# Transposing the rotated queries and keys of a hybrid decoder layer by DMA instead of on TensorE

**Profiler page.** The page is one execution under the profiler, slowest core; times in us unless marked ns, Lnnn a source line. Parts: engine busy times, 40 slices in busy tenths (PEclk is TensorE's granted clock), DMA queues, the critical chain, the costliest instruction groups (busy, mean ns, idle before and its releaser), DMA issues.

```text
span 775.2 us, 13734 instructions; the slowest of 8 cores (768.0 to 775.2 us)
## 1 busy us (share of the span) xinstructions
PE 628.7 (81%) x4180; PEld 311.6 (40%) x4180; DVE 546.9 (71%) x1376; ACT 328.7 (42%) x525; POOL 286.9 (37%) x188
## 2 busy tenths in 40 slices
PE   0165574499899999998998989599999999998962
PEld 0021331244444544454444444254444544454431
DVE  0001452478788898889888548588788898888887
ACT  0040224135544654453356344446544654454431
POOL 3001011054344454444456015244354444444442
PEclk9998798699999999999999779799999999999987
DMA  8999998569663332234525658773172223323231
GB/s 154 188 179 172 195 268 97 66 186 187 98 214 75 76 104 76 78 103 130 184 79 176 197 172 167 91 195 95 47 206 77 84 78 76 76 83 95 69 90 55
DMA packets 67091, 97.60 MB, mean 126 GB/s; under 512 B 43689, under 2 KB 49065, under 8 KB 64443
## 3 DMA queue, kind: packets, MB, share of 16 engines
q1 hardware_dynamic: 60219, 81.52, 41.0%
q0 software_dynamic: 6800, 15.21, 13.0%
HBM read 79.54 MB, written 24.38 MB: 134 GB/s over the span
## 4 chain that ended last, share of the span: by engine, by line
PE 48%; DMA 14%; DVE 13%; another core or an unknown queue 9%; issue 7%; SPq 2%; POOL 2%; ACT 2%; DVEq 1%; POOLq 0%; ACTq 0%
PE ps L308 26%; PE ps L344 9%; PE ps L325 6%; DMA gbc<-g 5%; DMA xt<-wout 3%; POOL qkr L1023 2%; DMA mixT<-mixed 2%; PE ps L332 2%; DVE rA L762 1%; PE ps L370 1%; DMA srs<-xT_s 1%; DVE Sst L937 1%; DVE rc L799 1%; DMA tabt<-tabs 1%
## 5 line engine op out<-in xcount | busy, mean ns | idle before, releaser
L344 PE MATMUL ps<-wog,mixT 128*128 128x512 bf16 x528 | 123.8, 389 | 10.4 <-DVE g L951 6.7
L1023 POOL TENSOR_TENSOR qkr<-rA,rB 128x1024 bf16<-128x1024 f32 x33 | 83.1, 2520 | 105.4 <-DVE rB L770 105.4
L1010 POOL TENSOR_TENSOR scr<-scr,smalls_s 128x1 f32<-128x1 f32 x33 | 45.6, 1382 | 179.4 <-DVE scr L829 177.2
L1004 POOL TENSOR_TENSOR ot<-ot,lnb_bc 128x1024 f32<-128x1024 f32 x32 | 75.6, 2361 | 92.4 <-ACT ot L654 61.9
L308 PE MATMUL ps<-wsb_ga,hT 128*128 128x512 bf16 x264 | 71.0, 418 | 25.0 <-DVE ot L809 22.4
L640 ACT ACTIVATE tg<-ps 128x1024 f32<-128x1024 f32 x33 | 33.8, 1024 | 117.9 <-PE ps L308 117.9
L344 PEld LDWEIGHTS ps<-wog,mixT 128*128 128x128 bf16 x528 | 52.2, 100 | 75.6 <-issue 16.8
L809 DVE TENSOR_TENSOR ot<-ps,gbc 128x1024 f32<-128x1024 f32 x32 | 39.2, 1224 | 56.2 <-DMA gbc<-g 30.0
L325 PE MATMUL ps<-hT,wsb_q 128*128 128x512 bf16 x256 | 64.4, 399 | 7.4 <-ACT hT L595 6.6
L308 PE MATMUL ps<-wsb_vr,hT 128*128 128x512 bf16 x264 | 66.1, 395 | 4.6 <-DMA wsb_vr<-w_vr 4.6
L308 PE MATMUL ps<-wsb_gr,hT 128*128 128x512 bf16 x264 | 64.5, 388 | 4.0 <-DMA wsb_gr<-w_gr 4.0
(11 more groups left out here) (141 smaller groups left out, 1102.9 us busy)
## 6 DMA issues: line engine op xcount, KB each, us to landing
xT_s<-xT SPq DMA_DIRECT2D x8, 2048.0 KB, 10.8
xt<-xp SPq DMA_DIRECT2D x32, 512.0 KB, 4.7
yp<-ot SPq DMA_DIRECT2D x31, 512.0 KB, 2.7
tabt<-tabs SPq DMA_DIRECT2D x33, 128.0 KB, 4.4
wog<-wada POOLq DMA_DIRECT2D x2, 1024.0 KB, 18.5
sld<-wada POOLq DMA_DIRECT2D x2, 1024.0 KB, 44.6
cch<-wada POOLq DMA_DIRECT2D x2, 1024.0 KB, 51.3
sld<-srT SPq DMA_DIRECT2D x8, 256.0 KB, 4.8
```

The source lines that it names most:

```text
L344: ins = e.matmul(bank(2 + nh), mixT[:, kc, :], wog[:, kc, nh * 512:(nh + 1) * 512], start=kc == 0, stop=kc == 7)
L1004: e.tensor_tensor(o, o, lnb_bc[:], ALU.add).then_inc(p_yout, 1)
L1010: e.tensor_tensor(rsl, vpl, smalls[:, 16:17], ALU.pow).then_inc(p_rsl, 1)
L1023: e.tensor_tensor(qkr[:].rearrange("p h d -> p (h d)"), rA[:], rB[:], ALU.add).then_inc(p_qk, 1)
```

**Timings so far.**

| | before |
|---|---|
| median of 3 runs | 782.95 us (776.75 to 803.48) |
| profiled execution | 776.74 us, span 775.2 us on its slowest core |
| TensorE busy | 628.7 us, 81% |
| VectorE busy | 546.9 us, 71% |
| ScalarE busy | 328.7 us, 42% |
| GpSimd busy | 286.9 us, 37% |
| hardware DMA queue | 60219 packets, 81.52 MB, 41.0% of 16 engines |
| granted TensorE clock, mean of a core | 0.935 to 0.951 |
| end of the chain of waits | TensorE 48%, DMA 14%, VectorE 13% |

**Computes.**

```python
def _front(x, c, w_ada, b_ada, w_in):
    shift, scale, gate = split(silu(c) @ w_ada + b_ada, 3)
    h = x * (1 + scale) + shift
    return split(h @ w_in, (q_a, k_a, v_a, g_a, q_r, k_r, v_r, g_r)), gate

# group A: causal attention in a window of 128, 8 query heads, 2 key heads of 64, learned sinks
# group B, per chunk of 128 rows and per head (4 heads of 128):
q_r = rotary(q_r, pos);  k_r = rotary(k_r, pos) * 128 ** -0.5
s = (q_r @ k_r.T) * dmat
o_r = s @ v_r + (q_r @ S) * q_decay
S = gamma ** 128 * S + (k_r * k_decay).T @ v_r

mixed = concat(o_a * silu(g_a), groupnorm(o_r) * gn_w * silu(g_r))
out = layernorm(alpha * x + gate * (mixed @ w_out)) * ln_w + ln_b
```

**Patch.** For each unit but the first, the transposes of qkr on TensorE and the copy from PSUM on ScalarE go away, and SyncE issues one transposing DMA from qkr to qkrT, in its order after the store of the output rows of u - 2 and before the transpose of mixed. It waits for the rotated heads and for the last reader of qkrT in unit u. The first unit keeps the old way. The score matrix and the next rotation wait for the DMA's semaphore. Three kinds of waits of TensorE for the rotation's products are added where the transposes used to imply them.

```diff
--- before.py
+++ after.py
@@ -268,8 +268,8 @@
     def sems(names):
         return [sem(n) for n in names.split()]
 
-    d_c0, d_bc, d_c1, d_c2, d_ln, d_xl, d_kc, d_vc, d_out, d_kf, d_vf, d_sp, d_gbc, d_c3, d_mt = sems(
-        "d_c0 d_bc d_c1 d_c2 d_ln d_xl d_kc d_vc d_out d_kf d_vf d_sp d_gbc d_c3 d_mt")
+    d_c0, d_bc, d_c1, d_c2, d_ln, d_xl, d_kc, d_vc, d_out, d_kf, d_vf, d_sp, d_gbc, d_c3, d_mt, d_qt = sems(
+        "d_c0 d_bc d_c1 d_c2 d_ln d_xl d_kc d_vc d_out d_kf d_vf d_sp d_gbc d_c3 d_mt d_qt")
     d_wa = [sem("d_wa%d" % k) for k in range(6)]
     d_wi = {k: sem("d_wi_" + k) for k in wsb}
     d_wo = [sem("d_wo%d" % k) for k in range(5)]
@@ -353,8 +353,10 @@
             out_half(1).then_inc(t_y, 1)
 
         def score_matrix(u):
-            e.wait_ge(a_qkrT, at(u))
-            if u > 0:
+            if u == 0:
+                e.wait_ge(a_qkrT, 1)
+            else:
+                e.wait_ge(d_qt, 16 * u)
                 e.wait_ge(v_gc, u)
             for h in range(4):
                 ins = e.matmul(bank(6, h * 128, (h + 1) * 128), qkrT[:, 4 + h, :], qkrT[:, h, :], start=True, stop=True)
@@ -437,6 +439,7 @@
         e.wait_ge(d_c1, 80)
         qk_transposes(0)
         e.wait_ge(d_wi["va"], 16)
+        e.wait_ge(v_rot, 1)
         project(0, 1, "va", t_zva)
 
         for u in range(U + 1):
@@ -455,6 +458,7 @@
                     e.wait_ge(v_mixA, u)
                 scores(u, "c", t_Sc)
                 if nxt:
+                    e.wait_ge(v_rot, at(u))
                     project(u + 1, 0, "qr", None)
                 e.wait_ge(v_P, at(u))
                 if n > 0:
@@ -490,13 +494,13 @@
                     attend(u, n)
                 if nxt:
                     chunk_in_seven(u, 0)
-                    qk_transposes(u + 1)
                     if u > 0:
                         e.wait_ge(v_gy, u)
                     project(u + 1, 2, "ga", None)
                     project(u + 1, 3, "gr", t_zg)
                     chunk_in_four(u)
                     chunk_in_seven(u, 2)
+                    e.wait_ge(v_rot, at(u + 1))
                     project(u + 1, 1, "va", t_zva)
             elif live:
                 score_matrix(u)
@@ -697,7 +702,6 @@
                 if nxt:
                     if todo:
                         evacuate_T(*todo[0], 7)
-                    evacuate_qkrT(u + 1)
                     tanh_gates(u + 1)
                     for index, (g, c) in enumerate(todo[1:]):
                         evacuate_T(g, c, 4 if index == 0 else 7)
@@ -1018,7 +1021,9 @@
         def rotate_add(u):
             e.wait_ge(v_rot, at(u))
             if u > 0:
-                e.wait_ge(t_qkr, u)
+                e.wait_ge(t_qkr, 1)
+                if u > 1:
+                    e.wait_ge(d_qt, 16 * (u - 1))
                 e.wait_ge(p_ks, u)
             e.tensor_tensor(qkr[:].rearrange("p h d -> p (h d)"), rA[:], rB[:], ALU.add).then_inc(p_qk, 1)
 
@@ -1121,6 +1126,13 @@
                 e.wait_ge(v_gy, SM + 1)
                 src = g18[1:2, :].unsqueeze(1).broadcast_to([1, 128, D])
             e.dma_start(out=gbc[:], in_=src).then_inc(d_gbc, 16)
+
+        def turn_heads(u):
+            e.wait_ge(p_qk, at(u))
+            if u - 1 == SM:
+                e.wait_ge(t_us, 16)
+            e.wait_ge(t_u, u)
+            e.dma_start(out=qkrT[:], in_=qkr[:].rearrange("p h d -> p (h d)"), transpose=True).then_inc(d_qt, 16)
 
         def turn_mixed(u):
             e.wait_ge(v_mixA, at(u))
@@ -1179,6 +1191,7 @@
             elif u >= 2:
                 store_y(u - 2)
             if live and u != SM and u < U - 1:
+                turn_heads(u + 1)
                 turn_mixed(u)
             if u == SM:
                 load_gate(1)
```

**Effect.** Change in run time: +1.6%.

| | before | after |
|---|---|---|
| median | 781.62 us (6 runs) | 790.57 us (6 runs) |
| ratio after to before | | 1.0161, 95% interval 1.0121 to 1.0201 |
| span, median core of each die | 771.5 and 770.2 us | 785.4 and 786.2 us |
| TensorE busy | 628.7 us | 615.9 us |
| ScalarE busy | 328.7 us | 298.7 us |

A forecast was written before the change was run, and what follows sets the result against it. The prediction took TensorE and VectorE as nearly full where the change acts. From 782.95 us, minus 10 and 3, plus 2 and 1, it got about 773, leaned to 771 us, 8 in 10 between 755 and 789.

The forecast's parts named there:

- a gain of 13 us on TensorE: Transposes taken off TensorE: 10 us in about 20 tiles where it is full, 3 us in the other 12.
- 1 us behind the sample unit: After the sample tile the heads' transpose comes later than before, costing 1 us more.
- a lean of 2 us downwards: From about 773 us to 771 us, because the profiled execution was itself at 776.7 us.
- the price of late landings: In a few tiles without attention pieces, slack below 1 us, a load holding the queue delays the added DMA: 2 us.
- a load that holds the queue: A load delaying the transposing DMA, 13.7 us in the worst landing, would use up the short tiles' slack.
- The strongest way to the other side: Transpose queues behind input loads in most tiles: 2 us late in 12, 1 us elsewhere, about 814 us; over 2% slower 0.16.
- the term of 10 us: In about 20 of 32 tiles, where TensorE is full, removing the transposes shortens the tile by 0.5 us each.
- The 0.25 us for each tile without pieces: In the other 12 tiles, where TensorE waits for the rotated heads, a gain of 0.25 us each, 3 us.
- the wait for the rotated heads, 21.2 us: TensorE's wait in the 12 other tiles mostly changes its name, becoming the gate projection's wait for the gated output.
- The 1.0 us copy off ScalarE: Taking this copy off ScalarE, which is 42% busy, gives nothing.

**Why the prediction was wrong.**

The forecast was 771 us, 1.5% faster: a gain of 13 us on TensorE, against it 2 us for DMAs that land late and 1 us behind the sample unit, and a lean of 2 us downwards. The kernel became 1.6% slower (790.57 against 781.62 us).

**Main cause: two of the 32 new DMAs land far too late, since they are issued late or stand behind bulk transfers in SyncE's queue.** The start of unit 1 (taken as the start of VectorE's masking in it, median of eight cores) moved back by 11.9 us against unit 0, and that of unit 4 by 10.8 us against unit 3. With the heads of just these two units transposed by TensorE again and the other 30 by DMA, the kernel took 773.27 us, 0.9937 of the kernel before; with all of them by DMA it is 1.0161 of it.

- *Unit 1.* SyncE issues this DMA after a wait for the output weights, at 112 us, while the heads were ready near 98; it landed 8.4 us later, and TensorE waited 22.5 us. Issued at 98.8 us it still landed at 116.1, behind a 2 MB load that had been issued at 84.6 and landed at 114.8. Issued ahead of that load it landed at 109.5. This agrees with the Trainium skill, "DMA: Bandwidth & Descriptors", section "Queues, rings and completion order": each DMA engine takes the descriptors of a ring in the ring's order. That section also says that completion is not promised in this order. The traces fit both: these two changed places with their issue, but a 0.5 MB load issued 4.5 us behind the 2 MB load landed 0.4 us ahead of it (118.8 against 119.2 us).
- *Unit 4.* Two copies of 0.96 MB from HBM to HBM are issued 15 to 16 us ahead of it in the same queue; it took 17.2 us to land. With unit 1's DMA issued early and the copies left out it took 3.2 us, the lateness that unit 4 adds went from +10.9 to -0.4 us, and the kernel was 13.4 us shorter than with the early issue alone. With the copies in place and TensorE transposing unit 4's heads the added lateness was 0.0 us, so the copies alone aren't the loss either. Whether it is their place in the queue or their traffic, no run tells apart here.
- *Unit 2.* The longest landing, 21.1 us, cost nothing: it lies in a unit of 41 us. A late landing is paid only where the slack is shorter.

**The step that failed: the price of late landings, 2 us.** At units 1 and 4 alone it came to 22.7 us; the other units together gained about 8, and the last unit started 14.4 us late. The price was derived from one tile in the middle of the kernel, with 3.8 us of slack, and from the median landing of the other transposing DMA, 3.1 us. That is right for such tiles: the new DMA landed in 3.2 us as a median, and in units 19 to 32 the kernel with DMAs gained as much on the kernel before (4.4 us) as a kernel that leaves all these transposes out (3.9 us). What wasn't asked is what else the queue holds at the other 31 units. The kernel before already showed it. Its queue shows a wait for the weights up to 109 us and copies of nearly 2 MB at 170 us, and the longest landing of its own transposing DMA, the 13.7 us that the forecast put down to "a load that holds the queue", is the one behind these copies:

```profile
169.83 0.67 SPq L1172 DMA_DIRECT2D kold<-ckT  x1
170.54 6.66 SPq L1173 DMA_DIRECT2D vold<-cvN  x1
...
188.28 5.07 SPq L1130 DMA_TRANSPOSE mixT<-mixed  x1
```

Transposes on TensorE do not pass through that queue. The DMA of the output rows does, but it is needed later and made TensorE wait only once in the kernel before, 2.1 us; the heads are needed within some 6 us.

**The strongest way to the other side** (the new DMA queues behind the input loads, 1 to 2 us in most tiles) named the right mechanism, queueing behind bulk transfers, but in the wrong place: a little in most tiles, 814 us. In most tiles nothing was late; the 2 MB input loads, one in four tiles, landed in 9.5 us as a median, well ahead of the next heads.

**The gain was too large: 13 us forecast, 8.4 us measured** (interval 5.5 to 11.3) with the transposes left out altogether. Part of the gap is another late DMA: in that kernel unit 5 began 3.8 us later against unit 4 than before, because the output rows' own DMA landed late behind the two copies. The rest is the term of 10 us. TensorE's busy share of 18.00 in 18 us was read as "0.5 us less work shortens the tile by 0.5 us" in 20 tiles. But only 17 prompt tiles hold pieces of the attention projection. In nine of the eleven with two pieces the kernel after is 0.45 to 0.84 us shorter, 5.0 us in all; in the four with one piece the difference is 0.00 to 0.02 us, and the tile at 602 to 620 us, from which the forecast read the 18.00 us, is one of these. The 0.25 us for each tile without pieces held: nine of them gave 0.29 us on average. The end of the tile at 602 to 620 us, before and after, with VectorE's last operation of the old tile (`lnw_bc`) and first of the new (`Pr`):

```profile
617.63 0.39 PE L360 MATMUL ps<-qkrT 128*128 128x128 bf16 x4
...
617.89 1.27 DVE L835 SCALAR_TENSOR_TENSOR ot<-ot,scr,lnw_bc 128x1024 f32<-128x1024 f32 x1
...
619.08 0.68 DVE L870 TENSOR_TENSOR Pr<-ps,maskR_s 128x512 bf16<-128x512 f32 x1
```

```profile
635.88 0.39 PE L362 MATMUL ps<-qkrT 128*128 128x128 bf16 x4
...
636.58 1.28 DVE L838 SCALAR_TENSOR_TENSOR ot<-ot,scr,lnw_bc 128x1024 f32<-128x1024 f32 x1
...
637.78 0.68 DVE L873 TENSOR_TENSOR Pr<-ps,maskR_s 128x512 bf16<-128x512 f32 x1
```

Before, the mask starts 1.45 us after the scores do, and 1.90 us after. In both it starts as soon as VectorE is through with the row before. So the mask waits for VectorE, and the 0.45 us that TensorE saved became 0.45 us more between the scores and the mask. TensorE was busy and yet not what the tile waited for.

**Right in the main:** the wait for the rotated heads, 21.2 us, would mostly be taken over by the wait for the gated output. That one went from 22.4 us in 3 pieces to 37.7 in 13. Of the 15.3 us more, 8.4 are in short waits; the other 6.9 are in two long ones, at units 1 and 18, that were there before (14.6 and 7.2 us) and grew to 18.2 and 10.5. The 1 us behind the sample unit was right too: unit 17 added 0.2 to 1.4 us in the kernels that kept this DMA. The cause was told only as "later than before": SyncE issued it at 474.8 us, behind its waits for the stores of the sample states, with the heads ready at 437.6 and their buffer last read at 468.0, and TensorE waited 3.8 us. The 1.0 us copy off ScalarE was forecast to give nothing; no run tried it alone.

**Not a cause: the lower clock by itself.** The mean granted clock fell from about 0.94 to 0.93. It goes with the waits. In the kernel after, it was 1.00 (2.4 GHz) ahead of the long wait and 0.50 (1.2 GHz) behind it. The columns are those of busy time by stretch (window, length, PE, PEld, DVE, ACT, POOL, granted clock, DMA share, GB/s):

```profile
94.00:98.00 4.00, 4.00 (x32) 2.07 (x28) 3.79 (x14) 1.92 (x6) 1.77 (x1) 1.00 0.96 199
...
120.50:123.00 2.50, 2.38 (x13) 1.23 (x14) 1.69 (x2) 0.73 (x1) 0.00 (x0) 0.50 0.99 261
```

With units 1 and 4 back on TensorE the median clock of the dies was 0.942 and 0.946, as in the kernel before (0.941 and 0.944). The low clock does add to the two jumps: the first score group after the long wait took 0.58 us instead of 0.38, and the clock was back at 1.00 only at 125 us, 4 us behind the end of this wait, and at 217 us, 5 us behind that of unit 4. No run separates this share.

**Open:** the 0.9 us that unit 18 adds in the kernel after (0.1 to 1.0 in the others with this DMA), and why, with the transpose of unit 1 put ahead of the 2 MB load, only the median core got faster (779.0 to 777.0 us) and not the slowest, whose time counts (783.1 and 782.8). No run looked into either.

**What to carry to other kernels.**

In this kernel a DMA that replaces work of an engine had to be priced not by its median landing but by what its queue holds at each place where it is issued: go through all issues of the queue, the first tiles above all, and keep the engine's way for the places where bulk transfers or a wait of the issuing engine stand in front. A mix of both ways was worth 2.2% here over the DMA everywhere. And a busy share of 100% didn't say that removed work shortens a tile: look at which engine the next tile's first operations wait for.

**What the hardware showed.**

- A transpose of one queue landed behind the bulk load issued ahead of it: 114.8 us for the load and 116.1 for the transpose; with the two exchanged, 109.5 for the transpose and 119.2 for the load. The order isn't strict: in the second case a 0.5 MB load issued at 109.7 landed at 118.8, ahead of the 2 MB load issued at 105.2.
- Behind bulk transfers issuing itself takes long: SyncE's transposing DMA of the heads took 1.24 us to issue in usual tiles, 10.64 us behind the 2 MB load, and 16.13 us at unit 2 of the kernel after, behind the load of the gate rows. What stands behind it in SyncE's program is issued only then.
- With the median landing at 3.2 us, 32 more transposing DMAs raised the DMA share of the two tiles shown by 0.11 and cost the tile nothing that the traces show.
